# Gate and up projections of a SwiGLU block as three fp32r products of split operands

**Trace summary.** How to read it: one execution, slowest core, us unless ns; L and a number is a source line. 1 busy time by engine, 2 the same in 40 slices (tenths; PEclk the granted TensorE clock), 3 DMA queues, 4 the chain that set the end, 5 groups by cost and what they waited for, 6 DMA issues and landing times.

```text
span 488.9 us, 7997 instructions; the slowest of 8 cores (468.6 to 488.9 us)
## 1 busy us (share of the span) xinstructions
PE 411.3 (84%) x3177; PEld 389.1 (80%) x3177; DVE 181.6 (37%) x511; ACT 130.3 (27%) x253; POOL 149.3 (31%) x202
## 2 busy tenths in 40 slices
PE   1869769993129679599799999989999999999995
PEld 1859768892129579498697999978999999999994
DVE  2897204650037276235910224264123333331002
ACT  4823013232101314233374333053130010001000
POOL 5956076352202524518446153000320000000211
PEclk9989979997659859989999999999999999999998
DMA  7887877989989898920843695695388777878801
GB/s 214 294 153 156 227 238 207 180 156 205 151 181 232 190 263 142 192 81 0 315 193 111 241 323 188 193 365 218 118 302 292 267 286 291 282 273 296 289 1 46
DMA packets 19949, 102.08 MB, mean 209 GB/s; under 512 B 4564, under 2 KB 7344, under 8 KB 11356
## 3 DMA queue, kind: packets, MB, share of 16 engines
q1 hardware_dynamic: 14624, 84.82, 57.3%
q0 software_dynamic: 3392, 15.85, 14.6%
q10 hardware_dynamic: 1896, 0.89, 0.7%
HBM read 99.72 MB, written 14.40 MB: 233 GB/s over the span
## 4 chain that ended last, share of the span: by engine, by line
PE 51%; DMA 6%; DVE 4%; ACT 1%; issue 1%; DVEq 0%; ACTq 0%
PE bank L640 24%; PE bank L624 13%; PE bank L913 8%; DMA out_v_dram<-vT 5%; DVE yc L1300 2%; DMA raw<-w_dram 1%; PE bank L784 1%; PE bank L882 1%; PE bank L699 1%; DVE vT L1236 0%; ACT w_hi L932 0%; PE bank L688 0%; PE bank L809 0%; PE bank L802 0%; PE bank L680 0%
## 5 line engine op out<-in xcount | busy, mean ns | idle before, releaser
L624 PE MATMUL bank<-h,w_hi 128*128 128x356 f32 (+1 forms) x448 | 101.0, 347 | 19.7 <-DVE h L1198 11.0
L624 PEld LDWEIGHTS bank<-h,w_hi 128*128 128x128 f32 x448 | 82.4, 207 | 22.5 <-issue 11.9
L640 PE MATMUL bank<-xn,raw 128*128 128x136 f32 x832 | 96.9, 279 | 0.0
L640 PEld LDWEIGHTS bank<-xn,raw 128*128 128x128 f32 x832 | 96.6, 190 | 0.0
L368 POOL TENSOR_TENSOR w_lo<-raw,w_hi 128x1024 fp32r<-128x1024 f32 x18 | 42.9, 2383 | 104.8 <-ACT w_hi L932 104.8
L586 POOL TENSOR_SCALAR xn<-xT,vec 128x136 f32<-128x136 f32 x24 | 18.1, 756 | 185.6 <-DVEq L1412 185.6
L932 ACT ACTIVATE w_hi<-raw 128x1024 fp32r<-128x1024 f32 x32 | 33.6, 1055 | 105.4 <-PE bank L624 69.9
L624 PE MATMUL bank<-h,w_lo 128*128 128x356 f32 (+1 forms) x224 | 59.5, 337 | 0.0
L624 PE MATMUL bank<-m_part,w_hi 128*128 128x256 f32 x256 | 48.5, 290 | 2.9 <-issue 1.2
L624 PEld LDWEIGHTS bank<-m_part,w_hi 128*128 128x128 f32 x256 | 40.2, 194 | 4.4 <-issue 2.0
L624 PEld LDWEIGHTS bank<-h,w_lo 128*128 128x128 f32 x224 | 42.5, 201 | 0.0
(11 more groups left out here) (194 smaller groups left out, 469.2 us busy)
## 6 DMA issues: line engine op xcount, KB each, us to landing
raw<-w_dram SPq DMA_DIRECT2D x63, 1024.0 KB, 5.9
out_sk_dram<-ck_dram SPq DMA_DIRECT2D x4, 1530.0 KB, 34.9
out_sv_dram<-cv_dram SPq DMA_DIRECT2D x4, 1530.0 KB, 33.7
ks_T<-ks_dram POOLq DMA_DIRECT2D x5, 768.0 KB, 9.0
vs<-vs_dram POOLq DMA_DIRECT2D x1, 3840.0 KB, 15.2
strip<-e_scratch_dram POOLq DMA_DIRECT2D x12, 256.0 KB, 8.1
x_all<-x_dram SPq DMA_DIRECT2D x8, 356.0 KB, 9.4
strip<-o_scratch_dram POOLq DMA_DIRECT2D x12, 96.0 KB, 8.3
```

Source lines behind the costliest of these rows:

```text
L624: last = pe.matmul(out[:, 0:cn], wt[i][:, w], rhs[:, kc, part, c0:c0 + cn], start=kc == 0 and m == 0, stop=kc == KC - 1 and m == 2)
L640: last = pe.matmul(out[:, 0:OT], w[:, kc * P:(kc + 1) * P], rhs[:, kc, 0:OT], start=kc == 0, stop=kc == KC - 1)
```

**Starting point.**

- time, median of 3 (lowest to highest): 488.7 us (488.16 to 491.52)
- profiled execution, slowest core: 488.9 us (8 cores: 468.6 to 488.9)
- TensorE busy: 411.3 us (84%)
- VectorE, ScalarE, GpSimd busy: 181.6, 130.3, 149.3 us
- shares of the chain that ended last: TensorE 51%, DMA 6%, VectorE 4%
- line 640 (f32 products of dense slices) in that chain: 24%
- line 624 (fp32r products of split slices) in that chain: 13%
- granted TensorE clock, 375 to 440 us: 1.00
- bytes moved: 102.08 MB, mean 209 GB/s

**Reference program.**

```python
def swiglu(h, w_gate, w_up, w_down):
    return (jax.nn.silu(h @ w_gate) * (h @ w_up)) @ w_down
...
xp = xp + swiglu(rmsnorm(xp, norm_ffn_g[l]), w_ffn_gate[l], w_ffn_up[l], w_ffn_down[l])
...
xs = xs + swiglu(rmsnorm(xs, norm_ffn_g[l]), w_ffn_gate[l], w_ffn_up[l], w_ffn_down[l])
```

**Modification.** Gate and up slices become split slices. `x_part` holds the high and low part of the activations with the gain, `w_hi` and `w_lo` have four buffers each in this stage, and the space of `m_part` and the attention tiles is used anew. ScalarE makes the high parts two chunks ahead, after the tanh of a chunk; VectorE makes the low parts of three chunks out of four, GpSimd of the fourth. The up product is used unscaled, and its factor (`f_half`) is applied to the down products.

```diff
-SPLIT = [n for n, name in enumerate(ORDER) if name[0] in ("A", "G", "K", "V", "M")]
+SPLIT = [n for n, name in enumerate(ORDER) if name[0] in ("A", "G", "K", "V", "M", "FG", "FU")]
...
+LOW_ON_VECTOR = [0, 1, 2] + [SLICE["M", j] // 2 for j in range(8, 2 * KC, 2)] \
+    + [SLICE["FG", j] // 2 for j in range(FC) if j % 4 != 3]
...
+PARTS, FFN_PARTS = 2, 4
...
             times_gain(1, V_FFN)
+            for j in range(3, FC, 4):
+                low_part(pool, lo_by_pool, ("FG", j))
+                low_part(pool, lo_by_pool, ("FU", j))
...
             for j in range(FC):
-                dense_slice(("FG", j), xn2, (lambda kc: pe.wait_ge(xn_made, KC + kc + 1)) if j == 0 else None)
-                dense_slice(("FU", j), xn2)
+                split_slice(("FG", j), x_part, [(0, OT)], (lambda kc: pe.wait_ge(fx_lo, kc + 1)) if j == 0 else None)
+                split_slice(("FU", j), x_part, [(0, OT)])
...
+            act.wait_ge(*multiplied(("M", 2 * KC - 1)))
+            for j in range(2):
+                high_part(("FG", j))
+                high_part(("FU", j))
             for k in range(KC):
                 square_tile(1, k)
+                act.activation(x_part[:, k, 0, :], xT[:, k, :], ACT.Copy, scale=vec[:, V_FFN + k:V_FFN + k + 1]).then_inc(fx_hi, 1)
             token_root(1)
             for j in range(FC):
                 act.wait_ge(fg_made, j + 1)
                 if j >= 2:
                     act.wait_ge(m_made, j - 1)
                 act.activation(f_th[j % 2][:, :], f_g[j % 2][:, :], ACT.Tanh, scale=0.5).then_inc(th_made, 1)
+                if j + 2 < FC:
+                    high_part(("FG", j + 2))
+                    high_part(("FU", j + 2))
...
+            for j in range(2):
+                low_part(dve, lo_by_vector, ("FG", j))
+                low_part(dve, lo_by_vector, ("FU", j))
             for k in range(KC):
                 add_tile("XO", k)
+                dve.wait_ge(fx_hi, k + 1)
+                dve.scalar_tensor_tensor(out=x_part[:, k, 1, :], in0=xT[:, k, :], scalar=vec[:, V_FFN + k:V_FFN + k + 1],
+                                         in1=x_part[:, k, 0, :].bitcast(F32), op0=ALU.mult, op1=ALU.subtract).then_inc(fx_lo, 1)
...
                 dve.tensor_tensor(f_g[j % 2][:, :], src[:, 0:OT], rms[:, 0:OT], ALU.mult).then_inc(fg_made, 1)
                 dve.wait_ge(fg_made, j + 1)
                 dve.sem_inc(done, 1)
-                src, done = filled(dve, "FU", j)
-                dve.tensor_tensor(f_u[j % 2][:, :], src[:, 0:OT], f_half[:, :], ALU.mult).then_inc(fu_made, 1)
-                dve.wait_ge(fu_made, j + 1)
-                dve.sem_inc(done, 1)
+                if j + 2 < FC and (j + 2) % 4 != 3:
+                    low_part(dve, lo_by_vector, ("FG", j + 2))
                 dve.wait_ge(th_made, j + 1)
                 dve.scalar_tensor_tensor(out=f_m[j % 2][:, :], in0=f_th[j % 2][:, :], scalar=1.0, in1=f_g[j % 2][:, :],
                                          op0=ALU.add, op1=ALU.mult).then_inc(m_made, 1)
+                src, done = filled(dve, "FU", j)
                 dve.wait_ge(m_made, j + 1)
-                dve.tensor_tensor(gated[:, j, :], f_m[j % 2][:, :], f_u[j % 2][:, :], ALU.mult).then_inc(gated_made, 1)
+                dve.tensor_tensor(gated[:, j, :], src[:, 0:OT], f_m[j % 2][:, :], ALU.mult).then_inc(gated_made, 1)
+                dve.wait_ge(gated_made, j + 1)
+                dve.sem_inc(done, 1)
+                if j + 2 < FC and (j + 2) % 4 != 3:
+                    low_part(dve, lo_by_vector, ("FU", j + 2))
             for k in range(KC):
-                add_tile("D", k)
+
+                src, done = filled(dve, "D", k)
+                dve.tensor_tensor(f_d[k % 2][:, :], src[:, 0:OT], f_half[:, :], ALU.mult).then_inc(done, 1)
+                read_up(dve, "D", k)
+                dve.tensor_tensor(xT[:, k, :], f_d[k % 2][:, :], xT[:, k, :], ALU.add).then_inc(added, 1)
```

More of the change, by code:

```diff
@@ L106 @@
 LOADS.sort(key=lambda n: SLICE["XO", 0] // 2 - 0.5 if FFN_PAIR <= n < FFN_PAIR + MORE else n)
-LOW_ON_VECTOR = [0, 1, 2] + [SLICE["M", j] // 2 for j in range(8, 2 * KC, 2)]
+LOW_ON_VECTOR = [0, 1, 2] + [SLICE["M", j] // 2 for j in range(8, 2 * KC, 2)] \
+    + [SLICE["FG", j] // 2 for j in range(FC) if j % 4 != 3]
 LOW_NO = {}
@@ L124, in bucket_starts @@
     return [next(n for n in range(BUF + 1) if bucket(n) >= b) for b in range(32)] + [BUF + 8]
+PARTS, FFN_PARTS = 2, 4
+PART_SLOT = [s % PARTS if SPLIT[s] < SLICE["FG", 0] else (s - SPLIT_NO[SLICE["FG", 0]]) % FFN_PARTS for s in range(len(SPLIT))]
+PART_BEFORE = [max((m for m in range(s) if PART_SLOT[m] == slot), default=None) for s, slot in enumerate(PART_SLOT)]
 def split_place(n):
     s = SPLIT_NO[n]
-    return s, s % 2
+    return s, PART_SLOT[s]
 def unit_table(names, first_bank):
@@ L201, in layer_step @@
         s.close()
-        m_part = sb("m_part", [P, KC, 2, NM], F32R)
+        s = ExitStack()
+        m_part = sb("m_part", [P, KC, 2, NM], F32R, s)
+        s.close()
+        w_hi += [sb(f"w_hi{i}", [P, D], F32R) for i in range(PARTS, FFN_PARTS)]
+        w_lo += [sb(f"w_lo{i}", [P, D], F32R) for i in range(PARTS, FFN_PARTS)]
         mv_nat = [sb("mv_nat0", [P, D])]
@@ L205, in layer_step @@
         f_m = [sb(f"f_m{i}", [P, OT]) for i in range(2)]
-        f_g, f_u, f_half = (sq[0][:, OT:3 * OT], sq[1][:, OT:3 * OT], sq[0][:, 3 * OT:4 * OT])
-        f_g, f_u = ([t[:, i * OT:(i + 1) * OT] for i in range(2)] for t in (f_g, f_u))
+        f_g, f_half = sq[0][:, OT:3 * OT], sq[0][:, 3 * OT:4 * OT]
+        f_g, f_d = ([t[:, i * OT:(i + 1) * OT] for i in range(2)] for t in (f_g, sq[1][:, OT:3 * OT]))
         sq_sum = sq[1][:, 3 * OT:4 * OT]
@@ L235, in layer_step @@
         s = ExitStack()
+        s2 = ExitStack()
+        x_part = sb("x_part", [P, KC, 2, OT], F32R, s2)
+        s2.close()
         cmk_T = sb("cmk_T", [P, KC, NM], where=s)
@@ L332, in layer_step @@
             "x_max", "x_exp", "x_inv", "x_scaled", "xp_turned", "xo_made", "xso_made"))
-        added, fg_made, fu_made, th_made, m_made, gated_made, y_made = map(sem, (
-            "added", "fg_made", "fu_made", "th_made", "m_made", "gated_made", "y_made"))
+        added, fg_made, th_made, m_made, gated_made, y_made = map(sem, (
+            "added", "fg_made", "th_made", "m_made", "gated_made", "y_made"))
+        fx_hi, fx_lo = sem("fx_hi"), sem("fx_lo")
         MAIN, AUX = unit_table(main_units(), 0), unit_table(aux_units(), 4)
@@ L584, in times_gain @@
                 for k in range(KC):
-                    pool.wait_ge(added, KC * turn + k + 1)
-                    pool.tensor_scalar(xn2[:, k, :], xT[:, k, :], vec[:, gain + k:gain + k + 1], None, ALU.mult)\
-                        .then_inc(xn_made, 1)
+                    if gain != V_FFN:
+                        pool.wait_ge(added, KC * turn + k + 1)
+                        pool.tensor_scalar(xn2[:, k, :], xT[:, k, :], vec[:, gain + k:gain + k + 1], None, ALU.mult)\
+                            .then_inc(xn_made, 1)
                     if 1 <= k < KC - 1:
@@ L929, in high_part @@
                     act.wait_ge(first_loaded, 16)
-                if s >= 2:
-                    act.wait_ge(*multiplied(ORDER[SPLIT[s - 2]]))
+                if PART_BEFORE[s] is not None:
+                    act.wait_ge(*multiplied(ORDER[SPLIT[PART_BEFORE[s]]]))
                 act.activation(w_hi[i][:, :], src, ACT.Copy).then_inc(hi_made, 1)
@@ L935, in next_high @@
                 s = SPLIT_NO[SLICE[name]] + 2
-                if s < len(SPLIT):
+                if s < SPLIT_NO[SLICE["FG", 0]]:
                     high_part(ORDER[SPLIT[s]])
@@ L1504, in _ @@
                 k = slice(4 * i, 4 * i + 4)
-                dve.wait_ge(xn_made, 2 * KC + 4 * (i + 1))
+                dve.wait_ge(xn_made, KC + 4 * (i + 1))
                 dve.tensor_tensor(mixT[:, k, :], xn2[:, k, :], rms[:, 0:OT].unsqueeze(1).broadcast_to([P, 4, OT]), ALU.mult)\
```

**Effect.** The edit cost 7.6% of the run time.

| | before | after |
|---|---|---|
| times of single runs, us | 486.04 to 491.52 (4) | 522.65, 527.01, 620.37, 623.89 |
| ratio to before, 95% interval | | 1.0758 [1.0632, 1.0884] |
| profiled execution, its slowest core | 488.9 us | 520.9 us |
| mean of the 8 cores' spans | 478.6 us | 515.4 us |
| gate and up, until the first down product | 81.55 us | 117.87 us |

The change makes the kernel 7.6% slower.

What follows compares the result with a forecast made beforehand. The prediction took gate and up as TensorE-bound before and splitting-bound after: 90.5 us against 81.55, plus 0.3 for longer down tile ends, so +9 us: 498 us, range 487 to 533.

Steps and rivals of the forecast that it cites:

- the price of an fp32r product of 136 columns: Gate and up products: scaled from 118 ns at 256 columns to about 68 ns; at most 118 ns if nothing shortens.
- TensorE alone would give back 10 us: Gate and up: 48 fp32r products take 3.27 us a chunk against 3.71 before, over 22 chunks.
- the splitting would set the stage: Gate and up: splitting weights, tied to the loop reading the products, makes the stage 90.5 us against 81.55.
- The chain of splitting: Gate and up, VectorE's low parts: read 0.30, tanh 0.32, high 1.06, low 1.23, two operations 0.30 each, low 1.23: 4.74 us.
- steps in which VectorE makes the low parts: 15 of 20 steps in gate and up: 4.74 us each, about 4.95 with hand-overs.
- the step left to GpSimd: 5 of 20 steps in gate and up: ScalarE's two copies and tanh set 2.43 us.
- the main sum: Gate and up: 15 x 4.95 + 5 x 2.43 = 86.4 us, plus about 2.5 and 1.6, gives 90.5 us.
- a tail: Fp32r products below 256 columns do not get cheaper: at 118 ns stage 125 us (532 us); at f32's price 245 (650).

**Why the prediction was right on the direction and wrong on the cause.**

The main cause of the measured outcome: three fp32r products a block cost 3 x 111.6 = 335 ns, because each pays for bringing in its own stationary block of 128 columns of weights, where the f32 product cost 232 ns in two instructions, with two such blocks. Over 352 blocks that is 36.3 us of TensorE, which already ended last in this stage: 117.87 us in place of 81.55.

- The forecast was slower, 498 us with a range of 487 to 533. The time came out at 1.0758 [1.0632, 1.0884] of before, that is 520 to 532 us, in the upper part of the range and about four times the forecast loss (about 37 us where 9 were forecast).
- The step that failed: the price of an fp32r product of 136 columns. It was scaled by its columns, from 118 ns at 256 columns to 68 ns, and measured 111.6. With 32 moving columns in place of 136 a product cost 110 ns, with 192 it cost 108, and with a stationary block of 64 columns 64. The price at 256 columns stood just above a floor, and the scaling went through the floor. The f32 form was close to it too: an instruction with 136 columns took 115.8 ns, and with 64 or 96 columns it turned out to take about 111, so the stationary block was nearly the bound there already.
- From this the forecast drew that TensorE alone would give back 10 us and that the splitting would set the stage. Neither happened. TensorE waited for no part in the stage, and with nearly all splitting taken out the stage took 117.87 us again (ratio to before 1.0784).
- The chain of splitting (read, tanh, high part, low part, two short operations, low part) was rightly seen as a bound of its own, but one that lies behind TensorE. With only one product a block left it did set the stage, and there one of its terms was mis-sized: steps in which VectorE makes the low parts took 4.75 us where 4.95 were forecast, and the step left to GpSimd 1.60 where 2.43 were, but the step of VectorE beside GpSimd's low parts took 7.56. The forecast put nothing on the two working at the same time. Four steps took 18.67 us, where it makes 3 x 4.95 + 2.43 = 17.3.
- That the time came out slower and inside the range is luck as far as the main sum goes: the loss that it forecast was to come from splitting, which cost nothing in the gate and up stage. The range reached so far because the prediction also priced a tail, 532 us if a product stays at the 118 ns of 256 columns, and that is what came about, at 111.6 ns.
- That the count of products is the cause and not the fp32r form, the splitting or the columns: with high and low activations moved as one product of 272 columns (two products a block, the same 408 columns) and nearly all splitting left out, the stage took 83.7 us and the kernel 488.87 us, 1.004 [0.9999, 1.0081] of before. With the splitting kept, two products a block took 505.36 us and the stage 99.3, since the chain of reading and splitting, at 18.7 to 18.9 us for four chunks, then held TensorE up.

**What to carry to other kernels.**

Before scaling a matmul's price by its moving columns, look for the floor that its stationary block sets. On these runs that was 105 to 112 ns for 128 columns of 4-byte weights at every size tried up to 192 moving columns, and 256 columns took 118, so at such sizes it is the number of products that counts. Parts that share a stationary block should go through it side by side (here 272 columns, 128 ns) before anything else about the split is tuned. Here even that only drew level: two products a block took 83.7 us with nearly no splitting, the f32 form 81.55. And a split that moves work to other engines has to be read as a chain of its own, which shows only when TensorE gets faster.

**What the runs showed of the hardware that was not expected.**

- In one run the granted clock fell while TensorE was busy without a pause. In the kernel with mixed sizes it fell from 1.00 to 0.50 right after 24 products of 32 moving columns. It was 0.50 through the chunks of 64, 96 and 192 columns, rose to 1.00 while 256 columns moved (0.50 from 397 to 400 us, 1.00 from 402 to 405), stayed there with 272 columns and with stationary blocks of 32 and 64 columns, and fell again while products of 32 rows ran (0.79 in their stretch, 0.50 behind it). In the down projection it fell to 0.50 once more during products of 32 columns (0.85 from 551.8 to 556.5 us, 0.50 behind that). So a busy TensorE was no warrant of the full clock here; what in these sizes brings the clock down is not shown. The changed kernel's own stage was at 1.00 in its profile.
- VectorE and GpSimd were slower when they worked at the same time. In the kernel with two products a block a pair of GpSimd's low parts took 5.68 us (2 x 2.38 in the changed kernel), and beside it an operation of VectorE that takes 0.30 us elsewhere took 2.46 (timeline: start us, us, operation). In two of the five pairs GpSimd kept its 4.75 us, and VectorE's low part beside it took 3.14 and 3.16 in place of 1.23.

```profile
423.45 5.68 POOL L382 TENSOR_TENSOR w_lo<-raw,w_hi 128x1024 fp32r<-128x1024 f32 x2 [14.17 <-ACT w_hi L968]
...
426.83 2.46 DVE L1542 SCALAR_TENSOR_TENSOR f_m<-f_th,sq 128x136 f32<-128x136 f32 x1
```
